# ACT's weight roundings in the layers' attention, steps 0 to 7: one instruction of 2048 columns or two of 1024 around the step's exponentials

## The chip, the cores and the metric

One Trainium2 chip, one core of it. The metric is the device time of the whole program in microseconds, median of the runs. In the text PE is the TensorE engine (matmuls; PEld is its weight load), DVE is VectorE, ACT is ScalarE, POOL is GpSimd and SP is SyncE, whose queue starts the big transfers.

## The reference

Three transformer blocks over 256 tokens of width 1024: a first block with two kinds of attention and an MLP of 4096 hidden columns, then two layers of a second kind. The change touches the attention of those two layers only. Cut to that part:

```python
def hybrid_mixer(x, ...):
    h = x @ w_in                    # 1024 x 2304: dq, dk, dv, sq, sk, sv
    ...
    y_diff = diff_attention(dq, dk, dv, lam, subln_g, lambda_init)   # softmax(q0 k0) - lam softmax(q1 k1)
    ...
    y_swa = swa_sink_attention(sq, sk, sv, sink, mask)               # window of 128, a sink logit per head
    return jnp.concatenate([y_diff, y_swa], axis=-1) @ w_out

for l in range(2):
    x = layer_norm(ALPHA * x + 0.5 * swiglu(x, ...))
    x = layer_norm(ALPHA * x + hybrid_mixer(x, ...))
    x = layer_norm(ALPHA * x + 0.5 * swiglu(x, ...))
```

## The kernel before

All products with weights are made in three passes of fp32r: a weight w is kept as whi (w rounded) and wlo (w minus whi), the activations likewise, and the product is hi·hi + hi·lo + lo·hi. The weights come as "units" of 128 x 2048 numbers (1 MB) into a ring of buffers `raw`. For each unit ACT writes `whi` (`split_hi`, line 534, one ACTIVATE Copy of 2048 columns, which adds one to the semaphore `hi_done`), then DVE writes `wlo` (`split_lo`, line 542, or two halves of 1024 columns by `split_lo_half`, line 550), and PE multiplies (`tile_mm`, lines 1590 to 1592). No scheduler stands between: each engine runs the order in which the code is written, and every wait is on a semaphore.

The attention of a layer is a hand-written sequence of 23 steps (`STEPS`), run once per layer by each engine's own loop. Steps 0 to 7 bring the window attention, in eight parts f = 0 to 7 (a head group and a token tile). For part f:

- PE makes the scores (`layer_scores`, line 1842; f and f+1 together in even steps),
- DVE adds the mask and takes the maximum (`layer_max`, lines 1158 to 1164; it adds one to `top_ready`),
- ACT takes the exponentials (`layer_exps`, line 801: two ACTIVATEs of 257 columns, each with a read of its accumulator; one more in `e_ready`), in step f,
- DVE divides (`layer_probs`, lines 1174 to 1178; `a_ready`),
- PE transposes the result (`layer_turn_probs`, line 1859), parts f and f+1 in step f+2, and ACT copies it out of PSUM (`layer_read_pt`, line 807; `ptb`).

Beside that, in the same steps, PE works off "pieces" of the projection of dq, dk and dv (lines 1590 to 1592; four pieces a step in steps 0 to 5, then two), DVE applies the rotary embedding to dq and dk (`rotate_out`, lines 1128 to 1140, in steps 0, 2, 4 and 6), and PE transposes them (`layer_turn_qk`, line 1816, in step 3 for dq and step 7 for dk), for which it needs DVE's rotation of the second token tile. ACT reads these transposes into `qkt` (line 831) in steps 3 and 6, ahead of that step's exponentials. A table gives the units that ACT rounds in which step:

```python
ATT_HI = {0: 6, 2: 7, 4: 8, 6: 9, 8: 10, 10: 11, 16: 12, 17: 13, 19: 14}
```

In an even step below 8 ACT's order is: the rounding, copies of outputs (`ot_hi`, line 821) and of turned probabilities (`ptb`), in step 6 `qkt`, the step's exponentials. DVE's order in an even step below 8 is: a rotation, the two maxima f and f+1, the two divisions f and f+1, the halves of `wlo` (in step 6 one half stands ahead of the divisions).

Of the kernel before, what the change touches and what calls it, by code (L numbers as in the profile page):

```python
# [41 lines left out]
UB = 4 * BW  # L42
# [21 lines left out]
L_PROJ = 3 * FFN_S  # L64
# [8 lines left out]
HALF = UNITS // 2  # L73
# [18 lines left out]
ATT_HI = {0: 6, 2: 7, 4: 8, 6: 9, 8: 10, 10: 11, 16: 12, 17: 13, 19: 14}  # L92
# [40 lines left out]
SLOT_OF = [FIRST_RING[u % 5] if u < U_MLP else RING[(u - U_MLP) % 6] for u in range(U_ALL)]  # L133
# [7 lines left out]
def turn_of(u):  # L141

    return sum(SLOT_OF[v] == SLOT_OF[u] for v in range(u + 1))
# [3 lines left out]
TURN = [turn_of(u) for u in range(U_ALL)]  # L147
# [6 lines left out]
ACT = mybir.ActivationFunctionType  # L154
# [3 lines left out]
def build(nc, x, positions, ln1_g, w_in, q_norm_a, k_norm_a, q_norm_b, k_norm_b, sinks, w_branch_a,  # L158
# [19 lines left out]
    with ctx:  # L178
        def sb(name, shape, dt=F32, at=None):
            if at is None:  # L180
                return ctx.enter_context(nc.sbuf_tensor(name, shape, dt))
            return nc.alloc_sbuf_tensor_at(name, shape, dt, offset=at)

        def sem(name):
            return ctx.enter_context(nc.semaphore(name))
# [13 lines left out]
        raw = [sb(f"raw{j}", [P, UB], at=a) for j, a in enumerate(raw_at)]  # L199
        wlo = [sb(f"wlo{j}", [P, UB], F32R, at=a) for j, a in enumerate(raw_at)]  # L200
        whi = [sb(f"whi{j}", [P, UB], F32R, at=a) for j, a in enumerate(hi_at)]
# [42 lines left out]
        def little(name, shape, dt=F32):  # L244
            at = where[0]
            where[0] += -(-math.prod(shape[1:]) * (2 if dt == BF16 else 4) // 32) * 32
            assert where[0] <= at_xres
            return sb(name, shape, dt, at)
# [11 lines left out]
        part = little("part", [P, TT, ROPES])  # L260
# [34 lines left out]
        loaded = [sem(f"loaded{j}") for j in range(len(raw))]  # L295
# [7 lines left out]
        hi_done = sem("hi_done")  # L303
# [186 lines left out]
        def scaled_hi(act, u, blocks):  # L490

            j = SLOT_OF[u]
            for b in blocks:
                cols, k = slice(b * BW, (b + 1) * BW), 4 * (u % 2) + b
                m = act.activation(whi[j][:, cols], raw[j][:, cols], ACT.Copy, scale=g_cols[:, k:k + 1])  # L495
            return m

        def scaled_lo(dve, u, blocks):
            j = SLOT_OF[u]
            for b in blocks:  # L500
                cols, k = slice(b * BW, (b + 1) * BW), 4 * (u % 2) + b
                m = dve.scalar_tensor_tensor(wlo[j][:, cols], raw[j][:, cols], g_cols[:, k:k + 1],  # L502
                                             whi[j][:, cols].bitcast(F32), ALU.mult, ALU.subtract)
            return m
# [23 lines left out]
        def split_hi(act, u):  # L528
            j = SLOT_OF[u]
            act.wait_ge(loaded[j], 32 * TURN[u])  # L530
            if u < U_BRANCH:
                scaled_hi(act, u, range(4)).then_inc(hi_done, 1)
                return
            act.activation(whi[j][:, :], raw[j][:, :], ACT.Copy).then_inc(hi_done, 1)  # L534

        def split_lo(dve, u):
            j = SLOT_OF[u]
            dve.wait_ge(hi_done, u + 1)
            if u < U_BRANCH:
                scaled_lo(dve, u, range(4)).then_inc(lo_done, 1)  # L540
                return
            dve.tensor_tensor(wlo[j][:, :], raw[j][:, :], whi[j][:, :].bitcast(F32), ALU.subtract).then_inc(lo_done, 1)  # L542
# [103 lines left out]
        def xt_act(act, n, tiles=KD, toks=range(TT), banks=XT_BANKS, halves=range(2)):  # L646
            for t in toks:
                for b in halves:
                    m = min(4, tiles - 4 * b)
                    act.wait_ge(xt_tr, 4 * n + 2 * t + b + 1)  # L650
                    act.activation(xt_hi[:, 4 * b:4 * b + m, t * P:(t + 1) * P], xt_bank(banks, t, b, m),
                                   ACT.Copy).then_inc(xt_hi_done, 1)
# [125 lines left out]
        def layer_set(f):  # L778


            if f < HALF:
                return ps[:, 2:4, f % 2 * TOK:(f % 2 + 1) * TOK]
            b = 2 + 2 * (f % 2)
            return ps[:, b:b + 2, 0:TOK]
# [5 lines left out]
        def ebuf_of(f):  # L790
            return ebuf2[f % 3] if f < HALF else ebuf4[f % 4]

        def layer_exps(act, l, f):
            act.wait_ge(top_ready, UNITS * (l + 1) + f + 1)
            i, e = f % 4, ebuf_of(f)
            for r in range(KV):
                if f < HALF:
                    n, src = TOK + 1, e[:, r, 0:TOK + 1]
                else:
                    n, src = TOK, layer_set(f)[:, r, :]  # L800
                m = act.activation(e[:, r, 0:n], src, ACT.Exp, bias=ntop[:, i, r:r + 1], accum_out=den[:, i, r:r + 1])
            m.then_inc(e_ready, 1)
# [31 lines left out]
        def read_window_v(act, l, t):  # L834

            act.wait_ge(rope_read, 8 * l + 3 + t)
            act.activation(proj2[:, t, SV2:SV2 + KV * HD], ps[:, 6 + t, KV * HD:2 * KV * HD], ACT.Copy).then_inc(v_read, 1)
# [29 lines left out]
        def norm_act(act, q, t):  # L867

            act.wait_ge(mean_ready, 2 * q + t + 1)
            act.activation(squares[:, t, :], xres[:, t, :], ACT.Square, bias=nmean[:, t:t + 1],  # L870
                           accum_out=mv[:, t, 1:2]).then_inc(var_ready, 1)
# [45 lines left out]
        def _(act):  # L917
# [89 lines left out]
            for l in range(LAYERS):  # L1007
                u, g, n = U_LAYER + L_UNITS * l, MLP_S + 2 * FFN_S * l, XT1 + 4 * l
                ffn_act(act, u, g, 2 * l, (u + L_PROJ, u + L_PROJ + 1))
                norm_act(act, 3 * l, 0)  # L1010
                xt_act(act, n + 1, toks=(0,))
                norm_act(act, 3 * l, 1)
                split_hi(act, u + L_PROJ + 2)
                xt_act(act, n + 1, toks=(1,))
                for v in (3, 4, 5):
                    split_hi(act, u + L_PROJ + v)
                act.activation(scratch[:, :], ident[:, 0:1], ACT.Exp)
                for e in range(2):
                    layer_read_qk(act, l, e, 2 + e, 8 + 2 * e, 2)
                for t in range(TT):  # L1020
                    read_window_v(act, l, t)
                layer_read_qk(act, l, 2, 4, 12, 1)
                for i in range(STEPS):
                    if i == VALUES_0:
                        read_diff_v(act, l, u, 0)
                    if i == VALUES_1:
                        read_diff_v(act, l, u, 1)
                    if i == HEADS_0 + 1:
                        heads_act(act, n + 2, 0)
                    if i < HALF and i in ATT_HI:  # L1030
                        split_hi(act, u + L_PROJ + ATT_HI[i])
                    if i in WINDOW_OUTS:
                        window_out_act(act, l, WINDOW_OUTS[i])
                    for f in PT_READS.get(i, ()):
                        layer_read_pt(act, l, f)
                    if i in DIFF_TURNS:
                        layer_read_pt(act, l, DIFF_TURNS[i])
                    if i in (TURN_DQ, TURN_DK - 1):
                        e = 3 if i == TURN_DQ else 5
                        for j in range(2):  # L1040
                            layer_read_qk(act, l, e + j, 4 + j, 2 * (e + j - 3), 2)
                    if i < HALF:
                        layer_exps(act, l, i)
                    if i in DIFF_SCORES:
                        for j in range(2):
                            layer_exps(act, l, DIFF_SCORES[i] + j)
                    if i in DIFF_OUTS:
                        for j in range(2):
                            layer_out_act(act, l, DIFF_OUTS[i] + j)
                    if i >= HALF and i in ATT_HI:  # L1050
                        split_hi(act, u + L_PROJ + ATT_HI[i])
                heads_act(act, n + 2, 1)
                for t in range(TT):
                    norm_act(act, 3 * l + 1, t)
                    xt_act(act, n + 3, toks=(t,), banks=XT_BANKS_MIX)
                last = l == LAYERS - 1
                ffn_act(act, u + L_FFN2, g + FFN_S, 2 * l + 1, () if last else (u + L_UNITS, u + L_UNITS + 1))
                for t in range(TT):
                    norm_act(act, 3 * l + 2, t)
                    if not last:  # L1060
                        xt_act(act, n + 4, toks=(t,))
# [1143 lines left out]
```

## Time and profile before

| | us |
|---|---|
| median of 3 runs | 1321.81 (1321.19 to 1322.3) |
| profiled execution | 1321.39 |
| its span, first to last instruction | 1319.6 |
| PE busy | 1304.4 (99%) |
| DVE busy | 925.9 (70%) |
| ACT busy | 640.8 (49%) |

The two layers' attention steps 0 to 8 run from about 579 to 614 us and from about 1050 to 1085 us of the span. The rows further down are of five views: the page's busy times; groups of instructions by form (line, engine, operation, names, shapes, count, then busy us and mean ns, then idle time ahead); the list of waits (who waited for whom: total us, times, longest); the timeline of one engine (start, duration, engine, line, what it writes and reads; in brackets the time that the engine stood idle ahead of it and what ended that); and busy time by stretch with the granted TensorE clock. On ACT and DVE the next instruction starts some 0.1 us before the end of the one ahead.

### The profile page before, as it was taken

What the parts mean: (1) busy time and instruction counts of PE and PEld (TensorE: products, weight loads), DVE (VectorE), ACT (ScalarE), POOL (GpSimd) and SP (SyncE); (2) the same over time, 40 slices, a digit from 0 to 9 for tenths busy, and PEclk for the clock granted to TensorE, in tenths of its full rate; (3) what the DMA queues carried; (4) which work ended last, traced back from release to release, by engine and by line L of the source; (5) the groups of instructions that cost most, each with busy time, mean ns of one, the idle gap of its engine ahead of it and who ended that gap; (6) DMA issues with size and microseconds to landing.
All of it is one profiled execution on the core that took longest, in us unless ns stands there. A gap on an engine that the chain in (4) does not pass through costs nothing.

```text
span 1319.6 us, 17224 instructions
## 1 busy us (share of the span) xinstructions
PE 1304.4 (99%) x6977; PEld 1102.3 (84%) x6977; DVE 925.9 (70%) x1188; ACT 640.8 (49%) x839; POOL 67.1 (5%) x145
## 2 busy tenths in 40 slices
PE   9999999999999999999999999999999999999997
PEld 7877788888888888887888888888888877888886
DVE  5798767766647666788876666776666888676665
ACT  7767645343345444457554444444443566544441
POOL 3121000000000000000300000000000003000000
PEclk9999999999999999999999999999999999999999
DMA  9643475555555555553565555465555454655550
GB/s 296 211 147 97 128 239 180 193 189 192 194 202 191 192 191 192 191 151 103 170 216 191 192 191 192 159 236 192 188 191 183 160 128 131 230 189 189 192 186 33
DMA packets 155311, 238.11 MB, mean 180 GB/s; under 512 B 4264, under 2 KB 110784, under 8 KB 155232
## 3 DMA queue, kind: packets, MB, share of 16 engines
q1 hardware_dynamic: 154576, 235.95, 54.5%
q0 software_dynamic: 384, 0.54, 0.3%
q8 instruction: 55, 0.90, 0.3%
q10 hardware_dynamic: 272, 0.52, 0.1%
q14 instruction: 24, 0.20, 0.1%
HBM read 235.95 MB, written 1.05 MB: 180 GB/s over the span
## 4 chain that ended last, share of the span: by engine, by line
issue 88%; PE 5%; POOL 2%; POOLq 1%; ACT 1%; DVE 1%; DMA 0%; DVEq 0%; SPq 0%
POOLq L567 1%; POOL drs L568 1%; PE ps L1590 1%; PE ps L1592 1%; PE ps L1591 1%; PE ps L1660 1%; POOL rstd L568 1%; PE ps L1743 1%; POOL lrs L568 1%; PE ps L1752 0%; PE ps L1767 0%; DVE wlo L502 0%; DMA xres<-in_x_dram 0%; ACT ebuf L748 0%; ACT whi L495 0%
## 5 line engine op out<-in xcount | busy, mean ns | idle before, releaser
L542 DVE TENSOR_TENSOR wlo<-raw,whi 128x2048 fp32r<-128x2048 f32 x172 | 392.0, 2288 | 129.5 <-ACT whi L534 129.4
L534 ACT ACTIVATE whi<-raw 128x2048 fp32r<-128x2048 f32 x197 | 369.7, 1905 | 22.7 <-DMA raw<-in_w_up_dram 11.5
L1962 PE MATMUL ps<-xt_both,whi 128*128 128x512 f32 x1504 | 358.7, 390 | 0.0
L1962 PEld LDWEIGHTS ps<-xt_both,whi 128*128 128x128 f32 x1504 | 279.1, 188 | 55.9
L1967 PEld LDWEIGHTS ps<-xt_both,wlo 128*128 128x128 f32 x1504 | 193.3, 191 | 7.6
L1261 DVE TENSOR_REDUCE hid_a<-ps 128x512 f32<-128x1024 f32 (+1 forms) x98 | 115.4, 1178 | 118.9 <-PE ps L1967 118.8
L1967 PE MATMUL ps<-xt_both,wlo 128*128 128x256 f32 x1504 | 195.7, 283 | 0.0
L1590 PE MATMUL ps<-whi,ht_hi 128*128 128x512 f32 x480 | 187.7, 391 | 0.0
L1591 PE MATMUL ps<-wlo,ht_hi 128*128 128x512 f32 x480 | 187.3, 390 | 0.0
L1592 PE MATMUL ps<-whi,ht_lo 128*128 128x512 f32 x480 | 186.8, 389 | 0.0
L891 ACT ACTIVATE hid_b<-hid_a 128x512 f32<-128x512 f32 x40 | 25.2, 631 | 236.5 <-DVE hid_a L1261 236.5
L1590 PE MATMUL ps<-whi,xt_both 128*128 128x512 f32 (+1 forms) x288 | 112.7, 391 | 0.0
L1592 PE MATMUL ps<-whi,xt_both 128*128 128x512 f32 (+1 forms) x288 | 109.0, 378 | 0.0
L1591 PE MATMUL ps<-wlo,xt_both 128*128 128x512 f32 (+1 forms) x288 | 108.9, 378 | 0.0
L1592 PEld LDWEIGHTS ps<-whi,ht_lo 128*128 128x128 f32 x480 | 90.1, 188 | 19.1
L1590 PEld LDWEIGHTS ps<-whi,ht_hi 128*128 128x128 f32 x480 | 90.3, 188 | 17.4
L1591 PEld LDWEIGHTS ps<-wlo,ht_hi 128*128 128x128 f32 x480 | 90.3, 188 | 16.8
L906 ACT ACTIVATE ht_hi<-hid_b 128x512 fp32r<-128x512 f32 x36 | 22.8, 633 | 94.1 <-DVE hid_b L1284 94.1
L502 DVE SCALAR_TENSOR_TENSOR wlo<-raw,g_cols,whi 128x512 fp32r<-128x512 f32 x80 | 56.3, 768 | 11.8 <-ACT whi L495 11.8
L1590 PEld LDWEIGHTS ps<-whi,xt_both 128*128 128x128 f32 x288 | 54.3, 188 | 11.5 <-issue 2.6
L1592 PEld LDWEIGHTS ps<-whi,xt_both 128*128 128x128 f32 x288 | 54.2, 188 | 10.4
L1591 PEld LDWEIGHTS ps<-wlo,xt_both 128*128 128x128 f32 x288 | 54.3, 189 | 8.7
(231 smaller groups left out, 1335.7 us busy)
## 6 DMA issues: line engine op xcount, KB each, us to landing
raw<-in_ffn_w_in_dram SPq DMA_DIRECT2D x80, 1024.0 KB
raw<-in_ffn_w_out_dram SPq DMA_DIRECT2D x44, 1024.0 KB
raw<-in_w_in_dram SPq DMA_DIRECT2D x36, 1024.0 KB
raw<-in_w_up_dram SPq DMA_DIRECT2D x16, 1024.0 KB
raw<-in_w_down_dram SPq DMA_DIRECT2D x16, 1024.0 KB
raw<-in_w_out_dram SPq DMA_DIRECT2D x8, 1024.0 KB
raw<-in_ffn_w_in_dram SPq DMA_DIRECT2D x16, 512.0 KB
raw<-in_w_out_dram SPq DMA_DIRECT2D x8, 512.0 KB
```

Source lines behind the costliest of these rows:

```text
L502: m = dve.scalar_tensor_tensor(wlo[j][:, cols], raw[j][:, cols], g_cols[:, k:k + 1], whi[j][:, cols].bitcast(F32), ALU.mult, ALU.subtract)
L534: act.activation(whi[j][:, :], raw[j][:, :], ACT.Copy).then_inc(hi_done, 1)
L542: dve.tensor_tensor(wlo[j][:, :], raw[j][:, :], whi[j][:, :].bitcast(F32), ALU.subtract).then_inc(lo_done, 1)
L568: pool.tensor_tensor(dst, dst, half[:, 0:dst.shape[-1]], ALU.pow).then_inc(done, 1)
L891: act.activation(hid_b[:, 0, :], hid_a[:, 0, :], ACT.Silu).then_inc(hid_act, 2)
L906: act.activation(ht_hi[s % 2][:, 0:2, :], hidden2, ACT.Copy).then_inc(ht_hi_done, 2)
L1261: return dve.tensor_reduce(hid_a[:, j, k * TOK:(k + n) * TOK].rearrange("p (k n) -> p k n", k=n), ps[:, b:b + n, :].rearrange("p k (j n) - ...
L1590: pe.matmul(o, hi[:, k, tok], block_of(whi, u, b, width), start=start, stop=False)
L1591: pe.matmul(o, hi[:, k, tok], block_of(wlo, u, b, width), start=False, stop=False)
L1592: return pe.matmul(o, lo[:, k, tok], block_of(whi, u, b, width), start=False, stop=stop)
L1962: pe.matmul(o(k).rearrange("p (j n) -> p j n", j=2), whi[w][:, block(b, k)], xt_both[:, :, b, :], start=b == 0, stop=False)
L1967: m = pe.matmul(o(k)[:, 0:TOK], wlo[w][:, block(b, k)], xt_hi[:, b, :], start=False, stop=b == KD - 1)
```

## The change

In steps 0, 2, 4 and 6 of both layers the rounding is issued as two ACTIVATEs of 1024 columns, by a new function. The first stands where the whole one stood; the second stands directly behind the exponentials of the same step and carries the increment of `hi_done`. Roundings of steps 8 and later stay whole. The order of PE, DVE, POOL and SP is the same, instruction by instruction.

```diff
+        def split_hi_half(act, u, h):
+
+            j, part = SLOT_OF[u], slice(h * UB // 2, (h + 1) * UB // 2)
+            if h == 0:
+                act.wait_ge(loaded[j], 32 * TURN[u])
+            m = act.activation(whi[j][:, part], raw[j][:, part], ACT.Copy)
+            if h == 1:
+                m.then_inc(hi_done, 1)
...
                     if i < HALF and i in ATT_HI:
-                        split_hi(act, u + L_PROJ + ATT_HI[i])
+                        split_hi_half(act, u + L_PROJ + ATT_HI[i], 0)
...
                     if i < HALF:
                         layer_exps(act, l, i)
+                    if i < HALF and i in ATT_HI:
+                        split_hi_half(act, u + L_PROJ + ATT_HI[i], 1)
```

ACT, first layer, steps 0 to 3, before (`whi<-raw` is the rounding, `ebuf` rows are the exponentials of parts 0, 1, 2 and 3, `ptb` and `qkt` the copies out of PSUM):

```order
L534 ACTIVATE whi_64<-raw_50 128x2048
L801 ACTIVATE ebuf_0_99,den<-ebuf_0_99,ntop 128x257 x2
L801 ACTIVATE ebuf_1_100,den<-ebuf_1_100,ntop 128x257 x2
L534 ACTIVATE whi_65<-raw_51 128x2048
L807 ACTIVATE ptb_0_102<-ps 128x512
L801 ACTIVATE ebuf_2_101,den<-ebuf_2_101,ntop 128x257 x2
L807 ACTIVATE ptb_1_103<-ps 128x512
L831 ACTIVATE qkt_98<-ps 128x512 x2
L801 ACTIVATE ebuf_0_99,den<-ebuf_0_99,ntop 128x257 x2
```

and with the change (its lines are 9 further down):

```order
L541 ACTIVATE whi_64<-raw_50 128x1024
L810 ACTIVATE ebuf_0_99,den<-ebuf_0_99,ntop 128x257 x2
L541 ACTIVATE whi_64<-raw_50 128x1024
L810 ACTIVATE ebuf_1_100,den<-ebuf_1_100,ntop 128x257 x2
L541 ACTIVATE whi_65<-raw_51 128x1024
L816 ACTIVATE ptb_0_102<-ps 128x512
L810 ACTIVATE ebuf_2_101,den<-ebuf_2_101,ntop 128x257 x2
L541 ACTIVATE whi_65<-raw_51 128x1024
L816 ACTIVATE ptb_1_103<-ps 128x512
L840 ACTIVATE qkt_98<-ps 128x512 x2
L810 ACTIVATE ebuf_0_99,den<-ebuf_0_99,ntop 128x257 x2
```

The second halves stand between the exponentials of part 0 and of part 1, and between those of part 2 and the copies and exponentials of step 3.

ACT, first layer, steps 6 and 7, before:

```order
L534 ACTIVATE whi_68<-raw_54 128x2048
L821 ACTIVATE ot_hi<-ps 128x256
L807 ACTIVATE ptb_0_102<-ps 128x512
L807 ACTIVATE ptb_1_103<-ps 128x512
L831 ACTIVATE qkt_98<-ps 128x512 x2
L801 ACTIVATE ebuf_0_99,den<-ebuf_0_99,ntop 128x257 x2
L801 ACTIVATE ebuf_1_100,den<-ebuf_1_100,ntop 128x257 x2
```

and with the change:

```order
L541 ACTIVATE whi_68<-raw_54 128x1024
L830 ACTIVATE ot_hi<-ps 128x256
L816 ACTIVATE ptb_0_102<-ps 128x512
L816 ACTIVATE ptb_1_103<-ps 128x512
L840 ACTIVATE qkt_98<-ps 128x512 x2
L810 ACTIVATE ebuf_0_99,den<-ebuf_0_99,ntop 128x257 x2
L541 ACTIVATE whi_68<-raw_54 128x1024
L810 ACTIVATE ebuf_1_100,den<-ebuf_1_100,ntop 128x257 x2
```

Here the second half stands between the exponentials of parts 6 and 7.

## Rows read from the trace of the kernel before

**Rows 1.** The page, part 1: busy us, share of the span, instructions of each engine

```profile
PE 1304.4 (99%) x6977; PEld 1102.3 (84%) x6977; DVE 925.9 (70%) x1188; ACT 640.8 (49%) x839; POOL 67.1 (5%) x145
```

**Rows 2.** Waits from 572 to 640 us: total us, times, longest us

```profile
PEld ps L1859 <- DVE ebuf L1178: 1.0, 2, 0.6
```

**Rows 3.** Groups by form on ACT: shapes, count, busy us, mean ns, idle before

```profile
L534 ACT ACTIVATE whi<-raw 128x2048 fp32r<-128x2048 f32 x197 | 369.7, 1905 | 22.7 <-DMA raw<-in_w_up_dram 11.5 <-DMA raw<-in_w_in_dram 7.3 <-DMA raw<-in_ffn_w_in_dram 3.9
...
L864 ACT ACTIVATE normed<-xres 128x1024 f32<-128x1024 f32 x4 | 4.2, 1054 | 7.7 <-DVE xres L1492 7.7
```

**Rows 4.** Timeline of ACT, first layer, steps 0 to 7: start us, us, what

```profile
583.13 0.51 ACT L801 ACTIVATE ebuf<-ebuf,ntop 128x257 f32<-128x257 f32 x1 [2.45 <-DVE ntop L1164]
...
584.13 0.51 ACT L801 ACTIVATE ebuf<-ebuf,ntop 128x257 f32<-128x257 f32 x1
...
585.04 0.19 ACT L801 ACTIVATION_READ_ACCUMULATOR ebuf<-ebuf,ntop 128x1 f32 x1
...
591.79 0.51 ACT L801 ACTIVATE ebuf<-ebuf,ntop 128x257 f32<-128x257 f32 x1 [2.93 <-DVE ntop L1164]
...
601.74 0.51 ACT L801 ACTIVATE ebuf<-ebuf,ntop 128x257 f32<-128x257 f32 x1 [3.41 <-DVE ntop L1164]
...
608.56 1.09 ACT L831 ACTIVATE qkt<-ps 128x512 f32<-128x512 f32 x2 [1.17 <-PE ps L1816]
609.53 0.51 ACT L801 ACTIVATE ebuf<-ebuf,ntop 128x257 f32<-128x257 f32 x1
...
611.40 0.19 ACT L801 ACTIVATION_READ_ACCUMULATOR ebuf<-ebuf,ntop 128x1 f32 x1
```

**Rows 5.** Timeline of DVE, first layer, steps 0 to 7

```profile
585.41 0.15 DVE L1174 RECIPROCAL rden<-den 128x2 f32<-128x2 f32 x1
...
590.34 0.42 DVE L1140 TENSOR_TENSOR proj<-rope 128x256 f32<-128x256 f32 x1
...
595.34 0.17 DVE L1174 RECIPROCAL rden<-den 128x2 f32<-128x2 f32 x1 [1.57 <-ACT ebuf L801]
...
604.33 0.17 DVE L1174 RECIPROCAL rden<-den 128x2 f32<-128x2 f32 x1 [0.51 <-ACT ebuf L801]
...
607.01 0.42 DVE L1140 TENSOR_TENSOR proj<-rope 128x256 f32<-128x256 f32 x1
...
611.63 0.17 DVE L1174 RECIPROCAL rden<-den 128x2 f32<-128x2 f32 x1
...
612.14 0.35 DVE L1178 TENSOR_SCALAR ebuf<-ebuf,rden 128x256 f32<-128x256 f32 x1
```

**Rows 6.** Timeline of PE's weight loads, first layer, steps 3 to 8

```profile
591.02 1.02 PEld L1816 LDWEIGHTS ps<-ident,proj 128*128 128x128 f32 x8
...
605.61 0.86 PEld L1859 LDWEIGHTS ps<-ident,ebuf 128*128 128x128 f32 x8 [0.17 <-issue]
...
607.69 1.02 PEld L1816 LDWEIGHTS ps<-ident,proj 128*128 128x128 f32 x8
...
612.54 0.42 PEld L1859 LDWEIGHTS ps<-ident,ebuf 128*128 128x128 f32 x4 [0.39 <-DVE ebuf L1178]
```

**Rows 7.** Timelines of DVE and of PE's weight loads, second layer

```profile
1056.41 0.17 DVE L1174 RECIPROCAL rden<-den 128x2 f32<-128x2 f32 x1
...
1078.03 0.42 DVE L1140 TENSOR_TENSOR proj<-rope 128x256 f32<-128x256 f32 x1
...
1078.84 1.02 PEld L1816 LDWEIGHTS ps<-ident,proj 128*128 128x128 f32 x8
...
1083.69 0.42 PEld L1859 LDWEIGHTS ps<-ident,ebuf 128*128 128x128 f32 x4 [0.51 <-DVE ebuf L1178]
```

**Rows 8.** Busy us by stretch: PE PEld DVE ACT POOL, granted clock, DMA share, GB/s

```profile
608.00:612.00 4.00, 3.62 (x33) 2.86 (x32) 3.70 (x16) 3.31 (x11) 0.00 (x0) 1.00 0.05 19
...
1315.00:1319.60 4.60, 0.00 (x0) 0.00 (x0) 1.42 (x2) 0.00 (x0) 0.54 (x1) 0.55 0.31 114
```

## The prediction

> **What bounds the kernel now.** I read the page first: PE is busy for 1304.4 of 1319.6 us [rows 1]. So a change to ACT's instructions is worth nothing for the work it saves or adds; it counts only by what it does to PE's waits. The list of waits of the first layer's attention comes next: all that PE loses there to another engine in steps 0 to 8 is 1.0 us, in front of the transposes of parts 6 and 7, where it waits for DVE's divisions [rows 2]. That is what could be gained, and about as much in the second layer. Third come the timelines of ACT, DVE and PE side by side, since PE has hardly any slack at two of its waits. DVE ends the rotation of dq's second tile at 590.34 + 0.42 = 590.76, and PE takes it up at 591.02, 0.26 us later [rows 5, 6]. For dk it is 607.43 against 607.69, again 0.26 [rows 5, 6]. So DVE's delays in steps 0 to 7 reach PE almost whole.
>
> **What is removed: half of each rounding from ahead of the exponentials.** It was hidden. The exponentials of parts 0, 2 and 4 start after ACT has stood idle 2.45, 2.93 and 3.41 us, each time for DVE's maxima, and those of part 6 behind `qkt`, for which ACT stood idle 1.17 us until PE had turned dk [rows 4]. A rounding that ends 0.85 us sooner only makes these idle times longer. I cost it at nothing.
>
> **What is added: 0.95 us in front of something that DVE waits for, four times a layer.** The trace has no rounding of 1024 columns. The nearest row is an ACTIVATE of 1024 columns, 1054 ns; the 2048 columns take 1905 ns [rows 3], so a column is 0.83 ns and the rest some 0.2 us. Back to back the next instruction starts earlier than the end: two copies that end at 608.56 + 1.09 = 609.65 are followed at 609.53 [rows 4], so 0.1 us overlaps. The second half thus moves what stands behind it by 1.05 - 0.10 = 0.95 us. The ends are 0.90, half of a whole rounding's 1.80 (no fixed part for the second instruction), and 1.05 (no overlap); I take 0.95, from the row of the same width.
>
> A rule of the Trainium skill asks for more: "ScalarE: Activation LUTs", under "Rules for kernel authors", says to budget about 0.3 us for an ACTIVATE beside 0.83 ns a column. An estimate from it is 1.15 us for each half, and the total below would then be near 1330.3. The row of 1054 ns speaks against it.
>
> Now where the 0.95 us goes, in the first layer:
>
> - Step 0. The exponentials of part 0 end, those of part 1 began at 584.13 and their last read ended at 585.04 + 0.19 = 585.23 [rows 4]. The half comes between, so it is 586.18. DVE's division of part 1 began at 585.41 [rows 5]; now at 586.21 (0.03 us after its releaser). DVE is 0.80 us late. Until the rotation of dq nothing on DVE waits, so that ends at 590.76 + 0.80 = 591.56, and PE, there at 591.02 [rows 6], stands for 0.6 us.
> - Step 2. The exponentials of part 2 follow DVE's maxima (591.79, idle before) [rows 4], so they are 0.80 late. Behind them come the half, `ptb`, `qkt` and the exponentials of part 3 without a gap, and DVE waited for these (595.34, idle 1.57) [rows 5]. The delays add: 0.80 + 0.95 = 1.75.
> - Step 4. The exponentials of part 4 follow DVE again (601.74) [rows 4] and are 1.75 late; the half pushes those of part 5, for which DVE stood idle at 604.33 [rows 5]. DVE is 2.70 late.
> - Step 7's turn. The rotation of dk ends at 607.43 + 2.70 = 610.13; PE had the turn at 607.69 [rows 5, 6] and now has it at 610.18, 2.49 late. The delay passes through PE here and loses the slack.
> - Step 6 on ACT (in time behind that). `qkt` waits for PE's turn and is 2.49 late, so the exponentials of part 6 start at 609.53 + 2.49 = 612.02 [rows 4]. The fourth half follows, then those of part 7: their last read ended at 611.59, now at 611.59 + 2.49 + 0.95 = 615.03. The division at 611.63 moves to 615.07 and its end from 612.14 + 0.35 = 612.49 to 615.93 [rows 5]. PE took it at 612.54 [rows 6], and now takes it at 615.98.
>
> PE is **3.44 us** late after step 8. Some of that is spent on the way, at dq (0.6 us), at the turns of parts 4 and 5 (605.61, which the 2.70 us reach) [rows 6] and at dk; it isn't added to the 3.44. Second layer: there the division of part 1 starts straight at its releaser (1056.41) [rows 7], so the first step counts 0.95 and DVE is 2.85 late before dk. The rotation ends at 1078.45 + 2.85 = 1081.30, PE has it at 1081.35 against 1078.84, 2.51 late, and with the fourth half 3.46: the turn at 1083.69 moves to 1087.15 [rows 7]. From there PE, DVE and ACT are all late by about the same, and nothing later waited on a clock of its own, so nothing is given back.
>
> The later `hi_done` costs nothing: DVE takes up each of these units behind its division of part 1, 3, 5 or 7, and that waits for exponentials which now stand behind the second half on ACT.
>
> **Sum:** 3.44 + 3.46 = 6.90 us. The profiled execution took 1321.39 us with a span of 1319.6, so the span becomes 1326.5. That execution is 0.42 us under the median of 1321.81, on which I put the forecast: 1321.81 + 6.90 = **1328.7 us**, 0.52% slower.
>
> **Rivals.**
>
> *The slack takes most of it.* DVE's idle 1.57 and 0.51 us would absorb the first three halves, and only the fourth, directly ahead of a wait on which PE already stands, would count: 2 x 0.95 = 1.9, so 1323.7. For it speaks that DVE does stand idle. Against it: both idle times end on ACT's exponentials themselves [rows 5], so they move with them. 6%.
>
> *Not slower: the copies come sooner.* With a shorter first half, `ot_hi` and `ptb` are read up to 0.85 us sooner. If DVE's divisions of parts 6 and 7 were late for this, the stalls of 1.0 us a layer would go [rows 2]: 1321.8 - 2.0 = 1319.8, within 0.2%. It decides if the exponentials of parts 1, 3, 5 and 7 have over 0.95 us of room behind the halves. Only part 1 shows room, 0.18 us between the read's end and the division [rows 4, 5]. 3%, and 1% more for anything faster.
>
> *The clock falls.* PE's new stalls are 0.4 to 1 us each, five or so within 25 us. The granted clock was 1.00 (2.4 GHz) from 608 to 612 us, where PE was busy 3.62 of 4 us, and 0.55 in the last 4.6 us, where PE had nothing [rows 8]. If it fell to the lower level (1.2 GHz) for the 8 us around dk's turn, PE's work there would take twice as long: 2 x 8 more, 1345. The second row is of a stretch in which PE had nothing at all, and no stall here is like it. 3%.
> That idling of PE throttles its clock and that the next work starts slow is what the Trainium skill says in "TensorE: Matmul & The Clock Gate", Part 1. The trace agrees only for the long idle stretch.
>
> *The change does not do what it says*, as when two halves cost no more than one and nothing waits behind them: same time, 1321.8. The order shows the halves between the exponentials, so 1%.
>
> **How the numbers follow.** The forecast has 86%. Its own range: one of the four halves hidden in both layers takes 1.9 off (1326.8); no overlap adds 8 x 0.1 = 0.8, and two issue gaps of 0.17 us [rows 6] at new stalls in each layer 0.7 (1330.2). With 0.3 us for the median's scatter I give 1326.5 to 1330.5. Outside are the rivals, 14%, and a few per cent of the forecast's case. A difference of 0.2% (2.6 us) is about what a measurement can tell from none. Slower by more: 0.86 + 0.03 + a little of the first rival = 0.90; within: 0.09; faster: 0.01.
>
> **What would show it.** Sixteen roundings of 1024 columns (two for each of four units in two layers), about 1.05 us each. ACT's second half directly behind the exponentials of parts 0, 2, 4, 6. PE waiting on DVE's rotation (line 1816) near 591.6 and 610.2, and at line 1859 for part 7 near 616.0. The delay of each engine against before should read 0.8, 1.75, 2.7 and 3.4 us after steps 0, 2, 4 and 7. It is wrong if DVE's divisions of parts 3 and 5 are late by under 1 us, or if PE catches up after step 8.

## The result and the profile after

The changed kernel takes 1329.97 us (median of 6 runs, 1327.79 to 1330.63) against 1321.59 us before (6 runs): a ratio of 1.0057, 95% interval 1.0045 to 1.007. It is slower, inside the range given. The profiled execution took 1329.95 us with a span of 1328.1.

One thing has to be known to read these numbers: the runs of every kernel here, the one before too, lie in two groups about 2 us apart, by what PE does in its first 10 us (last section). The two lower runs of the changed kernel are 1327.8 and 1327.9; the five lower runs of before lie from 1321.2 to 1322.3, with a median of 1321.4. Like against like the loss is **6.5 us** (the upper runs say the same: 1330.1 against the one of 1323.6); the profile before is of the lower group and the one after of the upper. So I measure the attention inside each trace, from the turn (PE's transposes) of sq ahead of step 0 (line 1816; 1827 in the changed kernel) to the scores of part 8 in step 8 (line 1842; 1853).

PE's totals, page of the changed kernel, part 1 (answers to [rows 1]):

```profile
PE 1308.8 (99%) x6977; PEld 1104.1 (83%) x6977; DVE 925.8 (70%) x1188; ACT 640.8 (48%) x847; POOL 67.2 (5%) x145
```

ACT's busy time has not changed at all (640.8), with 8 instructions more. The groups by form show the new ones; each takes 1046 ns:

```profile
L541 ACT ACTIVATE whi<-raw 128x1024 fp32r<-128x1024 f32 x16 | 16.7, 1046 | 0.0
```

PE's weight loads before, the two ends of the stretch (start us, us, engine, line, what; in brackets idle time ahead and its releaser):

```profile
574.20 1.03 PEld L1816 LDWEIGHTS ps<-ident,proj 128*128 128x128 f32 x8
...
614.52 0.73 PEld L1842 LDWEIGHTS ps<-qkt 64*128 64x128 f32 x8 [0.36 <-issue]
```

and of the changed kernel, with the stalls between them (answers to [rows 6]):

```profile
576.28 1.03 PEld L1827 LDWEIGHTS ps<-ident,proj 128*128 128x128 f32 x8
...
593.68 0.85 PEld L1827 LDWEIGHTS ps<-ident,proj 128*128 128x128 f32 x8 [0.61 <-DVE proj L1151]
...
606.55 0.73 PEld L1853 LDWEIGHTS ps<-qkt 64*128 64x128 f32 x8 [0.76 <-DVE ntop L1175]
...
610.00 0.42 PEld L1870 LDWEIGHTS ps<-ident,ebuf 128*128 128x128 f32 x4 [0.87 <-DVE ebuf L1189]
...
612.23 0.85 PEld L1827 LDWEIGHTS ps<-ident,proj 128*128 128x128 f32 x8 [0.62 <-DVE proj L1151]
...
616.49 0.42 PEld L1870 LDWEIGHTS ps<-ident,ebuf 128*128 128x128 f32 x4 [0.96 <-DVE ebuf L1189]
...
617.87 0.42 PEld L1870 LDWEIGHTS ps<-ident,ebuf 128*128 128x128 f32 x4 [0.96 <-DVE ebuf L1189]
...
619.85 0.73 PEld L1853 LDWEIGHTS ps<-qkt 64*128 64x128 f32 x8 [0.36 <-issue]
```

The stretch was 614.52 - 574.20 = 40.32 us and is 619.85 - 576.28 = 43.57: 3.25 us more. In the second layer it is 3.24 us more (43.53 against 40.29). Four waits of PE on DVE are new: the turn of dq (0.61), the scores of parts 6 and 7 (0.76, of which 0.35 is the gap that always stands there), part 5's transposes (0.87) and the turn of dk (0.62); those of parts 6 and 7 were there and have grown. These are idle times of the weight loads, which run ahead of the matmuls; what PE loses is the growth of the stretch.

Where it comes from, ACT of the changed kernel (answers to [rows 4]), steps 0 and 6:

```profile
586.21 1.05 ACT L541 ACTIVATE whi<-raw 128x1024 fp32r<-128x1024 f32 x1
587.16 0.49 ACT L810 ACTIVATE ebuf<-ebuf,ntop 128x257 f32<-128x257 f32 x1
...
614.88 1.05 ACT L541 ACTIVATE whi<-raw 128x1024 fp32r<-128x1024 f32 x1
615.84 0.50 ACT L810 ACTIVATE ebuf<-ebuf,ntop 128x257 f32<-128x257 f32 x1
```

The exponentials of part 1 start 0.95 us behind the start of the second half, those of part 7 0.96. And DVE's divisions of parts 1, 3, 5 and 7 (answers to [rows 5]), now all waiting on ACT's exponentials:

```profile
588.27 0.17 DVE L1185 RECIPROCAL rden<-den 128x2 f32<-128x2 f32 x1 [0.72 <-ACT ebuf L810]
...
599.16 0.17 DVE L1185 RECIPROCAL rden<-den 128x2 f32<-128x2 f32 x1 [2.52 <-ACT ebuf L810]
...
609.09 0.17 DVE L1185 RECIPROCAL rden<-den 128x2 f32<-128x2 f32 x1 [1.45 <-ACT ebuf L810]
...
616.95 0.17 DVE L1185 RECIPROCAL rden<-den 128x2 f32<-128x2 f32 x1 [0.52 <-ACT ebuf L810]
```

Less the 2.08 us by which this trace runs behind from the start on (576.28 - 574.20), and against 585.41, 595.34, 604.33 and 611.63 before, DVE is 0.78, 1.74, 2.68 and 3.24 us late.

### The profile page after: what moved, and what is told of

Read it like the earlier page. It is cut to its first block, busy times and chain, and to the rows that moved or that the text cites. A ratio compares the mean times of both kernels' runs of the same rounds, so it can differ in the third digit from the quotient of the medians.

```text
span 1328.1 us, 17232 instructions
## 1 busy us (share of the span) xinstructions
PE 1308.8 (99%) x6977; PEld 1104.1 (83%) x6977; DVE 925.8 (70%) x1188; ACT 640.8 (48%) x847; POOL 67.2 (5%) x145
## 3 DMA queue, kind: packets, MB, share of 16 engines
HBM read 235.95 MB, written 1.05 MB: 178 GB/s over the span
## 4 chain that ended last, share of the span: by engine, by line
issue 88%; PE 5%; POOL 2%; POOLq 1%; ACT 1%; DVE 1%; DMA 0%; DVEq 0%; SPq 0%
POOLq L576 1%; POOL drs L577 1%; PE ps L1671 1%; PE ps L1601 1%; PE ps L1603 1%; PE ps L1602 1%; POOL rstd L577 1%; PE ps L1754 1%; POOL lrs L577 1%; PE ps L1763 0%; PE ps L1778 0%; DVE wlo L502 0%; DMA xres<-in_x_dram 0%; ACT ebuf L757 0%; ACT whi L495 0%
## 5 line engine op out<-in xcount | busy, mean ns | idle before, releaser
L534 ACT ACTIVATE whi<-raw 128x2048 fp32r<-128x2048 f32 x189 | 354.5, 1905 | 22.4 <-DMA raw<-in_w_up_dram 11.2
```

## The experiments

All loss and gain figures of the traces are of the stretch defined above, each layer within its own trace. The medians and ratios of whole runs mix the two groups as they happened to fall (the kernel before stands at 1323.02 in the first four experiments and at 1323.15 in the rest), so for effects of 1 to 4 us the stretch is the better measure.

**Two halves, both ahead.** The split alone, nothing moved:

```diff
                     if i < HALF and i in ATT_HI:
-                        split_hi_half(act, u + L_PROJ + ATT_HI[i], 0)
+                        for h in range(2):
+                            split_hi_half(act, u + L_PROJ + ATT_HI[i], h)
...
-                    if i < HALF and i in ATT_HI:
-                        split_hi_half(act, u + L_PROJ + ATT_HI[i], 1)
```

> The rounding is two instructions of 1024 columns, both ahead of the exponentials where the whole one stood; nothing is moved. Theory (the loss comes from the 0.95 us that stand between exponentials and something DVE waits for): ACT spends 0.1 us more per unit where it stands idle 1.2 to 3.4 us anyway, PE's times in the attention are those of before within 0.1 us, total 0.0 us. Rival (two small instructions cost more than one, wherever they stand, by their fixed part or by the extra issue): a part of the 3.25 us a layer is here too, at least 0.5 us.

Measured: 1321.49 us, ratio 0.9995 (0.9986 to 1.0005). PE's stretch in the first layer:

```profile
574.07 1.03 PEld L1826 LDWEIGHTS ps<-ident,proj 128*128 128x128 f32 x8
...
614.40 0.73 PEld L1852 LDWEIGHTS ps<-qkt 64*128 64x128 f32 x8 [0.36 <-issue]
```

40.33 us against 40.32, in the second layer 40.32 against 40.29. Splitting costs nothing; the rival falls.

**The second half one step later**, behind the exponentials of the odd part:

```diff
-                    if i < HALF and i in ATT_HI:
-                        split_hi_half(act, u + L_PROJ + ATT_HI[i], 1)
+                    if i < HALF and i - 1 in ATT_HI:
+                        split_hi_half(act, u + L_PROJ + ATT_HI[i - 1], 1)
```

> The second half stands one step later, behind the exponentials of the odd part (1, 3, 5, 7), for which DVE waits last; the first half as in the changed kernel. Theory: no exponentials stand behind a half that DVE waits for, so DVE's divisions come at the times of before; the later hi_done can hold up DVE's halves of wlo in steps 0 and 2 by 0.0 to 0.2 us. PE's transposes of part 7 are 0.0 to 0.3 us later than before in each layer, total 0 to +0.6 us. Rival (it is the later hi_done that costs, since wlo comes later and PE's pieces wait for it): slower than the changed kernel, over 6.5 us.

Measured: 1322.13 us, ratio 0.9998 (0.9989 to 1.0007). The first layer:

```profile
574.65 1.02 PEld L1827 LDWEIGHTS ps<-ident,proj 128*128 128x128 f32 x8
...
615.13 0.73 PEld L1853 LDWEIGHTS ps<-qkt 64*128 64x128 f32 x8 [0.36 <-issue]
```

40.48 us, 0.16 more; 0.21 more in the second layer. `hi_done` comes later here than in the changed kernel, and nearly the whole loss is gone. So it is not the late `hi_done`, but what the half stands in front of. The 0.2 us that stay are within what was expected of DVE's waits in steps 0 and 2: DVE's halves of `wlo` start 0.07 us later behind the division of part 1 than before, and 0.17 us later behind that of part 3.

**Step 6 alone** halved as in the change, steps 0, 2 and 4 whole:

```diff
                     if i < HALF and i in ATT_HI:
-                        split_hi_half(act, u + L_PROJ + ATT_HI[i], 0)
+                        if i in (6,):
+                            split_hi_half(act, u + L_PROJ + ATT_HI[i], 0)
+                        else:
+                            split_hi(act, u + L_PROJ + ATT_HI[i])
...
-                    if i < HALF and i in ATT_HI:
+                    if i in (6,):
                         split_hi_half(act, u + L_PROJ + ATT_HI[i], 1)
```

> Only step 6 is halved and has its second half between the exponentials of parts 6 and 7; steps 0, 2 and 4 round as before. Theory (each half counts for itself and the delays add): PE takes part 7 at 613.48 instead of 612.54, 0.94 us later in each layer, total +1.9 us. Rival (the slack takes the first three, the stall that was there in step 8 is what costs): nearly the whole 3.25 us a layer stay, total +5 us or more.

Measured: 1324.79 us, ratio 1.0016 (1.0007 to 1.0025). PE's transposes of parts 6 and 7 in the first layer:

```profile
611.64 0.42 PEld L1873 LDWEIGHTS ps<-ident,ebuf 128*128 128x128 f32 x4 [0.61 <-DVE ebuf L1192]
...
613.41 0.42 PEld L1873 LDWEIGHTS ps<-ident,ebuf 128*128 128x128 f32 x4 [1.35 <-DVE ebuf L1192]
```

Part 6 waits as before (0.62), part 7 1.35 us instead of 0.39. The stretch is 0.95 us longer, in the second layer 0.98: 1.9 us in all, as expected. The rival, for which most of the loss sits here, falls.

**The whole rounding in between**, one instruction of 2048 columns:

```diff
-                    if i < HALF and i in ATT_HI:
-                        split_hi_half(act, u + L_PROJ + ATT_HI[i], 0)
...
                     if i < HALF and i in ATT_HI:
-                        split_hi_half(act, u + L_PROJ + ATT_HI[i], 1)
+                        split_hi(act, u + L_PROJ + ATT_HI[i])
```

> The whole rounding of 2048 columns, one instruction, stands where the second half stands; nothing is ahead of the exponentials. Theory (the delay is what stands in between, 1.80 us instead of 0.95): DVE is 1.65, 3.45 and 5.25 us late at its divisions of parts 1, 3 and 5; PE turns dk 5.0 us late, gains 0.2 us in that turn, and is 6.7 us late at part 7, in each layer; total +13.3 us. Rival (splitting is what costs): about 0. Rival (PE has slack for some of it): well under twice the 6.5 us of the change.

Measured: 1337.26 us (4 runs, 1336.25 to 1338.62), ratio 1.011 (1.0095 to 1.0125). The second layer, from the turn of sq to the scores of part 8:

```profile
1055.56 1.02 PEld L1825 LDWEIGHTS ps<-ident,proj 128*128 128x128 f32 x8
...
1098.30 0.42 PEld L1868 LDWEIGHTS ps<-ident,ebuf 128*128 128x128 f32 x4 [0.95 <-DVE ebuf L1187]
...
1100.53 0.42 PEld L1868 LDWEIGHTS ps<-ident,ebuf 128*128 128x128 f32 x4 [1.81 <-DVE ebuf L1187]
...
1102.52 0.73 PEld L1851 LDWEIGHTS ps<-qkt 64*128 64x128 f32 x8 [0.36 <-issue]
```

46.96 us, 6.67 more than before, as expected (6.7). One instruction instead of two, and twice the loss of 3.24 us: the loss goes by the length of what stands between. The first layer has the same stalls (0.96 and 1.81 us) and loses 8.20 us. The 1.5 us on top are PE's clock. Busy us by stretch (PE, PEld, DVE, ACT, POOL), then the granted clock, DMA share and GB/s, first layer and then second, around the end of the stall of 1.81 us (621.15 and 1100.53):

```profile
620.00:622.00 2.00, 0.85 (x5) 0.85 (x6) 1.69 (x4) 2.00 (x5) 0.00 (x0) 0.82 0.00 0
622.00:624.00 2.00, 2.00 (x6) 1.61 (x6) 1.70 (x3) 1.24 (x2) 0.00 (x0) 0.50 0.03 8
...
1100.00:1102.00 2.00, 1.46 (x9) 1.28 (x10) 2.00 (x5) 2.00 (x2) 0.00 (x0) 1.00 0.00 0
1102.00:1104.00 2.00, 2.00 (x13) 1.22 (x12) 1.74 (x2) 0.63 (x2) 0.00 (x0) 1.00 0.00 0
```

From 622 to 624 us the granted clock is 0.50 (1.2 GHz). The same instructions behind the stall, part 7's transposes and the fourth matmul behind them, first layer and then second (PE timeline):

```profile
621.15 1.05 PE L1868 MATMUL ps<-ident,ebuf 128*128 128x128 f32 x4 [1.58 <-DVE ebuf L1187]
...
623.28 0.63 PE L1599 MATMUL ps<-whi,xt_both 128*128 128x512 f32 x1
...
1100.54 0.66 PE L1868 MATMUL ps<-ident,ebuf 128*128 128x128 f32 x4 [1.58 <-DVE ebuf L1187]
...
1101.73 0.40 PE L1599 MATMUL ps<-whi,xt_both 128*128 128x512 f32 x1
```

From these transposes to the scores of part 8 it is 624.69 - 621.15 = 3.54 us in the first layer and 1102.52 - 1100.54 = 1.98 in the second: 1.56 more, where 8.20 - 6.67 = 1.53 was to be explained. A falling clock was the third rival of the prediction; with the change's own stalls, none above 1 us, it did not come about: the granted clock is 1.00 through both layers of its trace, and also in the traces of the single steps, behind stalls of up to 1.47 us.

**Steps 2 and 4 alone** (the edit of step 6 alone, with `(2, 4)` for `(6,)`):

> Only steps 2 and 4 are halved with the second half between the exponentials and the next part's; steps 0 and 6 as before. Theory (the delays add up on DVE and ACT, and PE's slack at the turn of dk takes only what the fourth half would have lost): DVE is 0.95 and then 1.90 us late at its divisions of parts 3 and 5; it carries 1.90 us to part 7, since it works without a gap there, so PE is 1.9 us later after step 8 in each layer; total +3.8 us. Rival (PE's slack takes a fixed share of each): at most half of that. Rival (the loss is at step 6 alone, as the idle time in step 8 suggests): about 0.

Measured: 1326.83 us, ratio 1.0025 (1.0013 to 1.0037). The first layer:

```profile
576.35 1.03 PEld L1830 LDWEIGHTS ps<-ident,proj 128*128 128x128 f32 x8
...
618.50 0.73 PEld L1856 LDWEIGHTS ps<-qkt 64*128 64x128 f32 x8 [0.35 <-issue]
```

1.83 us more, in the second layer 1.74: 3.6 us against 3.8 expected. The delays add, and DVE carries them past dk.

**Step 0 alone** (the same with `(0,)`):

> Only step 0 is halved with the second half between the exponentials of parts 0 and 1. Theory: DVE is 0.8 us (first layer) and 0.95 us (second) late from its division of part 1 on, PE stands 0.6 us at the turn of dq, and 0.8 and 0.95 us are left after step 8; total +1.7 us. Together with steps 2 and 4 (3.8) and step 6 alone (1.9 measured) the sum of the parts is 7.4, against 6.5 of the whole change; the difference is PE's slack and its quicker turn at dk, which only the whole change runs through with a half behind it. Rival (a delay this early is made up by step 8): 0 to 0.5 us.

Measured: 1324.61 us, ratio 1.0011 (1.0002 to 1.002). The first layer:

```profile
574.37 1.03 PEld L1830 LDWEIGHTS ps<-ident,proj 128*128 128x128 f32 x8
...
608.44 0.87 PEld L1830 LDWEIGHTS ps<-ident,proj 128*128 128x128 f32 x8 [0.19 <-DVE proj L1154]
...
615.45 0.73 PEld L1856 LDWEIGHTS ps<-qkt 64*128 64x128 f32 x8 [0.36 <-issue]
```

0.76 us more in each layer, 1.5 against 1.7 expected. The delay of a half in step 0 is not made up by step 8. The second layer was expected 0.15 us worse than the first and was not.

The parts give 1.5 + 3.6 + 1.9 = 7.0 us, the whole change 6.5. The expectation puts such a difference down to PE's slack and to the quicker turn of dk. In the first layer of the changed kernel these come to 2.68 - 2.46 = 0.22 us and 0.17 us (next section), more than the 0.29 us missing there; no run separates them.

**A version that should beat both.** The comparison shows that in step 6 ACT's two reads of dk's transposes (line 831, 1.0 us) stand in front of exponentials that DVE, and behind it PE, waits for. On the kernel before, with whole roundings:

```diff
-                    if i in (TURN_DQ, TURN_DK - 1):
-                        e = 3 if i == TURN_DQ else 5
+                    if i == TURN_DQ:
                         for j in range(2):
-                            layer_read_qk(act, l, e + j, 4 + j, 2 * (e + j - 3), 2)
+                            layer_read_qk(act, l, 3 + j, 4 + j, 2 * j, 2)
                     if i < HALF:
                         layer_exps(act, l, i)
+                    if i == TURN_DK:
+                        for j in range(2):
+                            layer_read_qk(act, l, 5 + j, 4 + j, 2 * (2 + j), 2)
...
-                    if i == AHEAD:
-                        split_lo_half(dve, u + L_PROJ + ATT_LO[i][0], ATT_LO[i][1]).then_inc(ahead_lo, 1)
-                    elif i in DIFF_SCORES and i in ATT_LO:
+                    if i in DIFF_SCORES and i in ATT_LO:
...
                         layer_probs(dve, l, i + 1)
+                    if i == AHEAD:
+                        split_lo_half(dve, u + L_PROJ + ATT_LO[i][0], ATT_LO[i][1]).then_inc(ahead_lo, 1)
```

> The kernel before, roundings whole, with what the comparison teaches applied to step 6: ACT takes the exponentials of parts 6 and 7 ahead of its two reads of dk's transposes (1.0 us), and DVE makes the first half of wlo of unit 8 behind the divisions of parts 6 and 7. Theory (PE's stall of 0.6 + 0.4 us at the transposes of parts 6 and 7 is ACT's and DVE's order): the exponentials of part 6 start at 608.5 instead of 609.5, the divisions end at 610.5 and 611.4, and PE waits 0.4 us for the reads instead of 1.0 us for the divisions: 0.5 us less in each layer, total -1.0 us. Rival (the reads, now last, hold PE as long): 0.

Measured: 1322.29 us, ratio 0.9992 (0.9983 to 1.0001), an interval that just takes in no change. PE and ACT in the first layer:

```profile
575.86 1.03 PEld L1818 LDWEIGHTS ps<-ident,proj 128*128 128x128 f32 x8
...
613.26 0.86 PEld L1861 LDWEIGHTS ps<-ident,ebuf 128*128 128x128 f32 x8 [0.49 <-DVE ebuf L1180]
...
615.86 0.73 PEld L1844 LDWEIGHTS ps<-qkt 64*128 64x128 f32 x8 [0.36 <-issue]
```

```profile
610.09 0.51 ACT L801 ACTIVATE ebuf<-ebuf,ntop 128x257 f32<-128x257 f32 x1 [1.04 <-DVE ntop L1166]
...
612.09 1.05 ACT L831 ACTIVATE qkt<-ps 128x512 f32<-128x512 f32 x2
```

The stretch is 40.00 us, 0.32 less than before, and 0.41 less in the second layer: 0.7 us of the 1.0 expected. The groups of runs don't overlap (lower: 1320.6 to 1320.8 against 1321.0 to 1322.1 of the kernel before; upper: 1322.3 to 1322.8 against 1322.9 to 1323.9). The wait of 0.49 us is put down to DVE, whose division of part 6 had been done since 611.84 + 0.35 = 612.19; what came last before 613.26 is the end of the reads, 612.09 + 1.05 = 613.14. The matmuls' own wait is put down to the reads (PE timeline):

```profile
613.29 1.07 PE L1861 MATMUL ps<-ident,ebuf 128*128 128x128 f32 x8 [0.27 <-ACT qkt L831]
```

So a part of the rival holds: the reads, now last, keep half of the stall. The version moves two things at once, ACT's reads and DVE's half of `wlo`; how much each gives was not measured apart.

**More work for PE at the start** stands in the last section.

## Why the prediction was right, point by point

- *What could be gained.* The reading was too high by nearly half. The 1.0 us of [rows 2] is idle time of PE's weight loads. The same list has a line for the matmuls, which stand only half as long (total us, times, longest):

```profile
PE ps L1859 <- DVE ebuf L1178: 0.5, 2, 0.4
```

  Another way to it, an estimate from the version that should beat both: it gained 0.32 us, and its transposes of parts 6 and 7 still start 613.26 - 611.92 = 1.34 us behind the products before them, where those of parts 4 and 5 in the kernel before start 605.61 - 604.58 = 1.03 behind theirs; 0.32 + 0.31 = 0.63. So PE lost 0.5 to 0.6 us a layer there, not 1.0, and the faster kernel of the second rival (1319.8, by 1.0 us a layer) was put too low. The sum doesn't use this term; the expectation of the version that should beat both does, and was too high with it.
- *The removed half is worth nothing.* Right. ACT's idle time in front of the exponentials of parts 0, 2 and 4 grew (3.71 us where it was 2.93, for instance) and no wait of PE got shorter. With both halves ahead nothing moved either.
- *The added 0.95 us.* Right: 0.95 and 0.96 us from the half's start to what follows, with 1046 ns for the instruction. The 1.15 us that the prediction estimated from "ScalarE: Activation LUTs" ("Rules for kernel authors") of the Trainium skill is not what was measured. That row of the table is for an ACTIVATE whose bias is a pointer operand, which the prediction left out; the rounding's call passes no bias.
- *The delays add along DVE and ACT.* Right: forecast 0.80, 1.75 and 2.70 us at the divisions of parts 1, 3 and 5, measured 0.78, 1.74 and 2.68. The runs of single steps (1.5, 3.6 and 1.9 us) show that each half counts by itself.
- *PE's slack of 0.26 us at dq and dk.* Right: stalls of 0.61 and 0.62 us there, where 0.6 was forecast for dq. The turn of dk was forecast 2.49 us late and is 612.23 - 607.69 - 2.08 = 2.46. One wait on the way was not foreseen, that of the scores of parts 6 and 7 for DVE's maxima (0.76 us); the delay passes through it to the same end and it adds nothing to the sum.
- *3.44 and 3.46 us after step 8.* The mechanism holds, the term behind the turn of dk was sized 0.2 us too high in each layer: 3.25 and 3.24 were measured. I let `qkt` be as late as the turn's first weight load. PE's eight transposes of dk themselves, before and after (PE timeline):

```profile
607.92 1.03 PE L1816 MATMUL ps<-ident,proj 128*128 128x128 f32 x8
```

```profile
612.23 1.09 PE L1827 MATMUL ps<-ident,proj 128*128 128x128 f32 x8 [0.19 <-DVE proj L1151]
```

  Behind running matmuls the first weight load (607.69) is 0.23 us ahead of its matmul; out of a stall both start together. From the first load to the last end it is 1.26 us before and 1.09 now, so the reads are 0.17 us less late than the load. With 0.17 less, the prediction's 3.44 becomes 3.27.
- *Nothing is given back after step 8.* Right: 3.25 + 3.24 = 6.49 us of the attention are the whole difference of the lower groups, 6.5.
- *The median.* 1328.7 against 1329.97: the forecast sum went onto a median of before that happened to be of the lower group (1321.81), while four of the six runs of the changed kernel are of the upper. The trace alone couldn't tell this. Like against like the sum was 0.4 us too high (6.90 against 6.5), and the median came out 1.3 us above the forecast by the groups. The range was not made for them; that both groups of the changed kernel (1327.8 and 1330.1) fall inside it, the upper by 0.4 us, is luck.

## What to carry to other kernels

ACT works its instructions off in order and waits for its inputs. Work in front of such a wait was free as long as it was shorter than the idle time (both halves ahead: 0.0 us); the same work between two results cost 3.25 us a layer, and behind the result that the consumer takes last 0.2 us. So before a filler is moved, look which of the two neighbouring results the consumer takes last. Split or whole, the price is the filler's length in front of that result, once for each time it stands there (0.95 us four times: 3.25 us; 1.80 us four times: 6.7 us), if the consumer and the engine hand work to each other without slack. The bounding engine's slack at its next waits (here 0.26 us) says how much of it is forgiven. And a stall is read from the matmuls' line as well as from the weight loads': here 0.5 against 1.0 us.

## What the runs showed of the hardware that was not expected

**Two groups of runs.** Of the 54 runs of the kernel before that were taken beside the experiments, 20 lie at 1321.0 to 1322.1 and 34 at 1322.9 to 1323.9 us, and those of the others fall into two groups likewise. Traces differ in the first 10 us of PE. Before (lower group), then changed kernel (upper group), ten idle transposes that stand in the program for no result (PE timeline):

```profile
6.56 1.26 PE L2032 MATMUL ps<-ident 128*128 128x128 f32 x10
```

```profile
6.80 2.34 PE L2043 MATMUL ps<-ident 128*128 128x128 f32 x10
```

The same work takes twice as long, and the first four matmuls behind it 2.06 instead of 1.17 us; from about 10.5 us on both run alike. That is the 2.1 us between these two traces. All ten traces fall into the two kinds: 1.25 or 1.26 us for these ten transposes in the six whose run is of the lower group, 2.34 us in the four of the upper. The record of the granted clock says 1.00 in both traces there, so it doesn't show this step. The traces don't point to PE's standing still: between its first transposes and 6.3 us the waits marked for PE come to 0.37 to 1.14 us in the five lower traces without filling, and to 0.26 to 0.42 us in the four upper. As a test, does PE's standing still in the first 6 us decide it? Four more idle transposes, on the kernel before:

```diff
             xt_half_pe(pe, 0, 0, 0, xres)
+            turn_idly(2)
             pe.wait_ge(g_rows_loaded, 16)
             pe.transpose(ps[:, 0, 0:KD], g_rows[:, :], ident[0:KD, 0:KD]).then_inc(g_turned, 1)
+            turn_idly(2)
             xt_half_pe(pe, 0, 0, 1, xres)
```

> The kernel before with four more idle transposes on PE in its first 6 us, two ahead of the wait for the gains' rows and two ahead of the second transposes of x, where PE stands 0.26 and 0.51 us. The runs of the kernel before lie in two groups, 1321.1 to 1321.9 and 1323.0 to 1323.9 us, and in the traces the first 10 us of PE run either at 0.10 us a transpose from about 6 us on, or at 0.21 us until about 10.5 us. Theory (PE's higher rate comes sooner if it doesn't stand still at the start): all runs in the lower group, within 0.3 us. Rival (the moment is not up to the kernel): two groups as before, each up to 0.5 us later for the added transposes.

Measured: 1321.83 us (11 runs), ratio 0.9997 (0.9988 to 1.0006). The waits are filled in its trace:

```profile
5.03 0.51 PE L2032 MATMUL ps<-ident 128*128 128x128 f32 x2
...
5.63 0.44 PE L2032 MATMUL ps<-ident 128*128 128x128 f32 x2
```

and still six runs are at 1321.2 to 1321.8 and five at 1323.2 to 1323.9. In the same comparison 9 of 29 runs of the kernel before are of the lower group, too close to 6 of 11 to tell a shift. Filling these gaps doesn't decide the group; what does is open.

**The clock fell in one of two like places.** With the whole rounding in between, stalls of 0.96 and 1.81 us, shortly one after the other, were followed by a granted clock of 0.50 in the first layer and 1.00 in the second. Ahead of these both layers have the same six stalls of 0.6 to 1.5 us, with the clock at 1.00. So a stall of this length may or may not cost another 1.5 us. The times of the four runs say a little more: each is 14.9 to 15.3 us above the kernel before of its own group, where twice 6.67 would be 13.3, so each run seems to have paid it about once. Only one run was profiled, so in which layer the others paid is not known. "TensorE: Matmul & The Clock Gate" of the Trainium skill has an idle PE lose its clock (Part 1); the fall in the first layer, behind a stand of 1.58 us, is of that kind, and the second layer shows that these stalls alone don't settle it.
